# Finer unit widths, widest first, with aligned expert code and an earlier unit table, in a one-layer encoder block with a mixture of experts

### What is the reference?

```python
x = x + mixer(rmsnorm(x))                         # phases A and B of the kernel
x = x + cross_attention(rmsnorm(x), rmsnorm(mem)) # phases A and B
h = rmsnorm(x)
logits = h @ w_router + b_router                  # 32 experts
top_val, top_idx = top_k(logits, 4); gates = softmax(top_val)
for each expert e, for each token t routed to it:
    gu = h[t] @ w_gate_up[e] + b_gate_up[e]       # 1024 x 2048
    g = min(gu[::2], 7); lin = clip(gu[1::2], -7, 7)
    act = g * sigmoid(1.702 * g) * (lin + 1)
    out[t] += gate * (act @ w_down[e] + b_down[e])  # 1024 x 1024
```

### Which lines change?

1. `WIDTHS` is every 8 from 256 down to 64, 25 widths; nine of them (128 to 64) go in halves (`columns`: `n > P` for one piece). A smaller number now means a wider unit, so the table sorts the widest first.
2. PE's chain of `If` and loops is replaced. Each width's body is a block that starts on a multiple of 256 instructions (`addr_align`), reads the next unit's width at its start, and at its end compares that width with its own, the next narrower one and so on, and branches straight to the body.
3. The table, its constants and the bias transpositions move into phase B's end. Phase B's end also issues the first unit's list, its gather, and the first two of its six weight slots (the other four are issued at phase C's start).

The table's steps on DVE are those of lines 1534 to 1587 before, in the same order; only its comparison with the widths is turned round (`is_ge`).

```diff
-NARROW = (96, 112)
-WIDTHS = NARROW + tuple(range(P, UNIT + 1, 8))
+WIDTHS = tuple(range(UNIT, P // 2 - 1, -8))
+SECOND = [(c, n) for c, n in enumerate(WIDTHS) if n >= P]
...
+    def run(eng, steps, aside=None, when=TILES + LAGS - 1):
...
+            if aside and c == when:
+                aside()
             cycle(at(c))
...
@@ SP, end of phase B @@
+            def biases():
+                sp.wait_ge(sc_v[HEADS - 1], TILES)
...
+                sp.dma_start(m.rawg[:], rows_.rearrange("(r p) c -> p r c", p=P)).then_inc(raw_in, 16)
...
             sp.wait_ge(h3_out, 16 * TILES)
+            sp.wait_ge(tab_v, 1)
+            sp.wait_ge(m.idx_in, 16)
+            e = field_of(sp, m, 0, 0, E - 1)
+            for i in range(2):
+                expert_weights(sp, m, d, i, e).then_inc(m.c_w[i], 16)
...
@@ POOL, end of phase B @@
             pool.wait_ge(scat, 16 * TOPK * TILES)
             pool.wait_ge(pads, 16 * 2 * (PAD // P))
+            pool.wait_ge(h3_out, 16 * TILES)
+            pool.wait_ge(tab_v, 1)
+            slots_of(nc, m, d, 0, 16)
+            gather(nc, m, d, 0)
...
@@ PE, end of phase B @@
             def rank(i, tile):
                 pe.wait_ge(mask_v, tile.n)
+                if tile.last:
+                    pe.wait_ge(bias_v, 1)
+                    nc.tensor.matmul(att[:, 0:E], m.ones[:], m.seen[:], start=True, stop=False)
+                    nc.tensor.matmul(att[:, 0:E], m.ones[:], mask[:], start=False, stop=True).then_inc(cnt_mm, 1)
...
+            def biases():
+                pe.wait_ge(yaT_v, TILES)
+                pe.wait_ge(raw_in, 32)
+                for r in range(2):
+                    nc.tensor.transpose(att[:, r * P:(r + 1) * P], m.rawg[:, r, 0:2 * P:2], m.ident[:])
...
+                last.then_inc(braw_mm, 1)
...
@@ DVE, end of phase B @@
+            def biases():
+                dve.wait_ge(braw_mm, 1)
+                nc.vector.tensor_copy(m.bg[:], att[:, 0:2 * P])
+                nc.vector.tensor_scalar(m.bl[:], att[:, 512:512 + 2 * P], 1.0, None, ALU.add)
+                nc.vector.tensor_copy(m.bd[:], att[:, 1024:1024 + 2 * P]).then_inc(bias_v, 1)
+                dve.drain()
...
+            dve.wait_ge(cnt_mm, 1)
+            dve.wait_ge(t_consts, 6)
+            nc.vector.tensor_copy(m.cnt[:], att[:, 0:E])
...
+            nc.vector.tensor_scalar(m.fit[:], m.widths[:], many, None, ALU.is_ge)
...
+            nc.vector.tensor_copy(m.tab[:], att[0:1, 1536:1536 + FIELDS * P]).then_inc(tab_v, 1)
...
@@ SP, start of phase C @@
-            for i in range(SLOTS):
-                if i == 2:
-                    for b in range(UB):
-                        sp.wait_ge(xg_in[b], 16)
+            for b in range(UB):
+                sp.wait_ge(xg_in[b], 16)
+            for i in range(2, SLOTS):
                 expert_weights(sp, m, d, i, e).then_inc(w_in[i], 16)
...
@@ PE, phase C @@
             def columns(n):
-                return ((0, P),) if n >= P else ((0, HALF), (HALF, HALF))
+                return ((0, P),) if n > P else ((0, HALF), (HALF, HALF))
...
+            def go(width, own, following, name):
+                here = [(k, f"width{k}") for k in own] + [(following, f"on_{name}")] * (following < len(WIDTHS))
+                for k, body in here + [(k, f"width{k}") for k in range(following + 1, len(WIDTHS))]:
+                    pe.br_eq(width, k, on_true=body, on_false=f"{name}_not{k}")
+                    nc.switch_bb(f"{name}_not{k}")
+                pe.br("no_more")
+                if following < len(WIDTHS):
+                    nc.switch_bb(f"on_{name}", parent=entry)
+                    pe.addr_align(bass.FETCH_BLOCK_INSTRUCTIONS, offset=0, max_nops=0)
+                    pe.br(f"width{following}")
+            go(width_of(pe, 0), (), 0, "first")
             for c, n in enumerate(WIDTHS):
-                begin, end = units_upto(pe, c - 1), units_upto(pe, c)
-                with pe.If(begin < end):
-                    with pe.Fori(begin, end) as u:
...
-                        unit(n, u, u1, w1, (u2, w2))
+                with nc.body(f"width{c}", parent=entry, valid_engines=[pe.engine]):
...
+                    next_width = width_of(pe, u1)
+                    unit(n, u1, w1, (u2, w2), next_width)
+                    pe.reg_add(at, at, 1)
+                    pe.br_lt(at, count, on_true=f"again{c}", on_false="no_more")
+                    nc.switch_bb(f"again{c}")
+                    go(next_width, (c,), c + 1, f"past{c}")
+            nc.switch_bb("no_more", parent=entry)
             turn_last(n_units(pe) + 1)
```

More of the change, by code:

```diff
@@ L87, with by_width, field_of, slots_of @@
     pass
+def by_width(eng, width, some, body):
+    if len(some) == 1:
+        return body(some[0][1])
+    half = len(some) // 2
+    with eng.If(width < some[half][0]):
+        by_width(eng, width, some[:half], body)
+    with eng.Else():
+        by_width(eng, width, some[half:], body)
+def field_of(eng, m, field, unit, most):
+    return eng.value_load(m.tab[0:1, field * P:(field + 1) * P][:, bass.ds(unit, 1)], min_val=0, max_val=most)
+def slots_of(nc, m, d, unit, n):
+    pool = nc.gpsimd
+    first = field_of(pool, m, 1, unit, E * SEQ - UNIT)
+    pool.dma_start(m.idx[:], d.slots[bass.ds(first, UNIT), :].rearrange("(b p) c -> p b c", p=P)).then_inc(m.idx_in, 16)
+    pool.wait_ge(m.idx_in, n)
+def gather(nc, m, d, unit):
+    def some(b, n=P):
+        nc.gpsimd.indirect_dma_start(m.xg[0:n, b, :], None, d.h[:],
+                                     bass.IndirectOffsetOnAxis(ap=m.idx[0:n, b, 0:1], axis=0)).then_inc(m.xg_in[b], 16)
+    some(0)
+    width = field_of(nc.gpsimd, m, 2, unit, len(WIDTHS) - 1)
+    by_width(nc.gpsimd, width, SECOND, lambda n: some(1, max(n - P, FEW)))
 def lay_out(nc):
@@ new lines, in _ @@
+            nc.vector.tensor_tensor_scan(m.cum[:], m.one[:], m.nun[:], 0.0, ALU.mult, ALU.add)
+            dve.drain()
+            expert, before, many, first, width, key, rank = (m.tcol[:, i:i + 1] for i in range(7))
+            nc.vector.tensor_scalar(m.le[:], m.cum[:], m.row[:], None, ALU.is_le)
+            dve.drain()
+            nc.vector.reduce_sum(expert, m.le[:], AX_X)
+            nc.vector.tensor_tensor(m.tmp[:], m.le[:], m.nun[:], ALU.mult)
+            dve.drain()
+            nc.vector.reduce_sum(before, m.tmp[:], AX_X)
@@ L1541, in _ @@
-            nc.vector.tensor_tensor_scan(cum[:], one[:], nun[:], 0.0, ALU.mult, ALU.add)
-            dve.drain()
-            expert, before, many, first, width, key, rank = (tcol[:, i:i + 1] for i in range(7))
-            nc.vector.tensor_scalar(le[:], cum[:], row[:], None, ALU.is_le)
-            dve.drain()
-            nc.vector.reduce_sum(expert, le[:], AX_X)
-            nc.vector.tensor_tensor(tmp[:], le[:], nun[:], ALU.mult)
-            dve.drain()
-            nc.vector.reduce_sum(before, tmp[:], AX_X)
```

324 lines of the change are left out of this document (148 added, 176 removed).

### Where does the old version spend its time?

The page is one execution under the profiler, slowest core; times in us unless marked ns, Lnnn a source line. Parts: engine busy times, 40 slices in busy tenths (PEclk is TensorE's granted clock), DMA queues, the critical chain, the costliest instruction groups (busy, mean ns, idle before and its releaser), DMA issues.

```text
span 2660.7 us, 54322 instructions
## 1 busy us (share of the span) xinstructions
PE 2434.2 (91%) x22047; PEld 2129.7 (80%) x22048; DVE 931.3 (35%) x2550; ACT 589.8 (22%) x1425; POOL 269.5 (10%) x328
## 2 busy tenths in 40 slices
PE   7999996899999739998887999999999999999975
PEld 4777773566665429997887999999999998999975
DVE  1232323344443324553433434434333332322211
ACT  2121211333333203322122122221221121111101
POOL 0000001011111011111101101111011000100000
PEclk9999997999999859998998999999999999999987
DMA  8400005000100149999887888888888776766520
GB/s 298 63 8 16 0 1 208 24 33 32 52 36 32 40 177 376 369 369 359 276 282 275 280 290 293 293 285 281 271 280 261 260 260 206 236 219 231 183 54 16
DMA packets 239936, 500.43 MB, mean 188 GB/s; under 512 B 16768, under 2 KB 19352, under 8 KB 239792
## 3 DMA queue, kind: packets, MB, share of 16 engines
q1 hardware_dynamic: 223568, 452.90, 47.3%
q0 software_dynamic: 16224, 45.34, 8.3%
HBM read 460.58 MB, written 33.42 MB: 186 GB/s over the span
## 4 chain that ended last, share of the span: by engine, by line
PE 59%; issue 4%; DMA 1%; DVE 0%; POOLq 0%; POOL 0%; DVEq 0%; ACT 0%; ACTq 0%
PE c_gu L1424 37%; PE c_gu L1444 18%; PE c_y L1398 2%; PE c_tr L1391 2%; DMA idx<-slots 0%; DMA xg<-h_rows,idx 0%; POOL out L1315 0%; PE c_tr L1384 0%; POOLq L1236 0%; DVE xT L1599 0%; DVE c_y L1530 0%; PE c_y L1380 0%; DVE y L1607 0%; POOLq L1244 0%; PE c_y L1372 0%
## 5 line engine op out<-in xcount | busy, mean ns | idle before, releaser
L1424 PE MATMUL c_gu<-xT,w 128*64 128x96 f32 (+10 forms) x11264 | 993.1, 277 | 77.5 <-issue 77.5
L1424 PEld LDWEIGHTS c_gu<-xT,w 128*64 128x64 f32 (+1 forms) x11264 | 981.0, 168 | 84.7 <-issue 84.0
L1444 PE MATMUL c_gu<-aT,w 128*64 128x96 f32 (+10 forms) x5632 | 492.5, 273 | 0.8 <-issue 0.8
L1444 PEld LDWEIGHTS c_gu<-aT,w 128*64 128x64 f32 (+1 forms) x5632 | 476.9, 161 | 7.3 <-issue 5.0
L1517 ACT ACTIVATE sg<-g 128x256 f32<-128x256 f32 x256 | 106.7, 417 | 943.3 <-DVE g L1620 943.3
L1607 DVE TENSOR_SCALAR y<-c_y,cur 128x512 f32<-128x512 f32 x128 | 93.3, 749 | 620.8 <-PE c_y L1398 620.1
L1620 DVE TENSOR_SCALAR g<-c_gu,bg 128x256 f32<-128x256 f32 x256 | 123.9, 484 | 397.7 <-PE c_gu L1424 390.5
L1522 ACT ACTIVATE yT<-c_gu,bd 128x256 f32<-128x256 f32 x256 | 121.2, 473 | 333.0 <-PE c_gu L1444 333.0
L310 PE MATMUL a_cv<-hT,w_in_sb 128*128 128x128 f32 x1536 | 176.6, 277 | 1.3 <-DVE hT L469 1.3
L310 PEld LDWEIGHTS a_cv<-hT,w_in_sb 128*128 128x128 f32 x1536 | 175.2, 194 | 1.6 <-DVE hT L469 1.6
L1311 POOL DMA_INDIRECT xg<-h_rows,idx x66 | 63.5, 962 | 833.6 <-PE c_tr L1391 766.4
(11 more groups left out here) (266 smaller groups left out, 1834.0 us busy)
## 6 DMA issues: line engine op xcount, KB each, us to landing
w<-in_w_gate_up SPq DMA_DIRECT2D x128, 2048.0 KB, 9.7
w<-in_w_down SPq DMA_DIRECT2D x64, 2048.0 KB, 9.3
xin<-in_x SPq DMA_DIRECT2D x16, 512.0 KB, 3.8
w_in_sb<-in_w_in SPq DMA_DIRECT2D x1, 6144.0 KB, 18.0
w_xkv_sb<-in_w_xkv SPq DMA_DIRECT2D x2, 2048.0 KB, 14.0
w_in_sb<-in_w_in SPq DMA_DIRECT2D x1, 4096.0 KB, 30.0
w_out_sb<-in_w_out SPq DMA_DIRECT2D x1, 4096.0 KB, 25.8
xin<-xin SPq DMA_DIRECT2D x8, 512.0 KB, 2.9
```

What stands on the lines that cost most here:

```text
L1424: last = nc.tensor.matmul(gup[at:at + m_, j % 4, half * UNIT:half * UNIT + n], w[i][:, k, c + 2 * at + half:c + 2 * (at + m_):2], xT[:, k, ...
L1444: last = nc.tensor.matmul(gup[at:at + m_, i % 4, 0:n], w[s_][:, k, c + at:c + at + m_], aT[:, k, 0:n], start=(k == 0), stop=(k == FS - 1))
```

### How long did it take before?

| what | value |
|---|---|
| median of three runs | 2663.58 us (2660.28 to 2664.13) |
| profiled execution's own time | 2662.29 us |
| its span, first to last instruction | 2660.7 us |
| around the span | 1.6 us |
| PE busy, share of the span | 2434.2 us, 91% |
| PEld / DVE / ACT / POOL busy | 2129.7 / 931.3 / 589.8 / 269.5 us |
| mean granted PE clock | 0.954 of full |
| phase C, first expert matmul to the end | 984 to 2660.7 us |
| longest idle of PE put down to "issue" | 77.5 us ahead of gate/up matmuls, 12.5 us ahead of `turn_last` |
| instruction queue q8 | 124 packets, 2.03 MB |

### What was expected?

PE, 91% of the span, bounds the kernel, its expert-phase idle being waits for code. Terms -58.3 - 15.1 - 11.0 - 50.0 - 1.8 + 47.3 - 11 - 0.5 = -100.4 us gave 2562 us; 8-in-10 range 2515 to 2602.

### What happened to the run time?

The edit saved 3.7% of the run time.

The changed kernel takes 2563.19 us (median of four runs, 2562.31 to 2564.06), the kernel before 2662.69 in the same comparison: a ratio of 0.9627, 95% interval 0.9611 to 0.9644. It was forecast at 2562 us. The total was met, but three terms of the sum (the far jumps, the code pieces of the narrow units, the head of phase C) were off by 5 to 10 us each, in both directions. A "return" is PE's step back to the start of the same body, a "join" its step into the next body; a "piece" is 256 instructions of code.

What follows compares the result with a forecast made beforehand.

Steps and rivals of the forecast that it cites:

- Step 1: Width 112: aligned bodies remove the five stalled returns and their slow matmuls, -58.3 us; other half-width returns cost nothing.
- Step 2: Jumps over empty widths: 37.6 us before, three at 7.5 after, -15.1; idle ahead of the last transpositions 12.5 to 1.5, -11.0.
- step 7: End of the kernel: the last scatter has 8 rows instead of 104, -0.5 us, at most -2.
- Step 3: Units of 128 and less: finer widths in halves cut PE time from 690.2 to 640.2 us, -50.0.
- Step 4: First unit, now 232: starting at the low clock costs 2.7 us, where the first unit was 4.5 over before, -1.8.
- Step 5: Narrow units: PE uses code faster than it comes, 5.8 us a piece, +47.3; bounds nothing to +78.
- rival B: Narrow units: a piece takes 6.4 us and the clock falls in the gaps, +30, 2592 us; chance 0.17.
- the forecast's own signs: Profile after: units of 88, 80 and the first 72 take 36 to 42 us each.
- Rival A: Narrow units: the wait for code is hidden and weights add +3, 2518 us; units 30 us or less; chance 0.20.
- C: Half-width returns: alignment misses and all eight stall at 11.7 us each, +93, 2655 us; chance 0.08.
- D: Padding branch drops held code: returns stall and joins wait for a neighbour's first piece, +184, 2746 us; chance 0.03.
- Step 6: Head of phase C: earlier table, list and gathers bring the first expert matmul to 973 us, -11; bounds -4 and -17.

Runs made afterwards that it cites:

- Run 1: The kernel before, with only the two half-width loops (96 and 112) starting on a piece boundary: 2611.46 us, ratio 0.9806.
- run 5: The changed kernel, but from the second unit on each weight slot loads only the first half of its rows: 2525.53 us, one run.
- run 9: The changed kernel, aligned only ahead of widths 256, 128, 112 and 72, first two weight slots issued in phase C: 2549.68 us, ratio 0.9578.
- Run 4: The changed kernel with the first two weight slots issued at phase C's start: 2562.47 us, ratio 0.9625.

### Why was the prediction right, and where not?

The forecast of the total, the sign of each step and the two main mechanisms (places in the code, code in single pieces) held. Three sizes did not: the far jumps, the price of a piece and the head. For the jumps the cause of the miss is in part open.

**Step 1, aligned bodies (-58.3): right.** Run 1 has it by itself, at -58.0 over the six units of 112. The eight returns that were to cost nothing cost 0.23 to 0.70 us each, 3.2 in all. (In the page before, slice 22 stands at 7 tenths beside the three with 8; all four lie in these stalls, between 1197 and 1463 us.)

**Step 2, far jumps (-15.1) and the tail (-11.0): the jumps were priced too high.** Three at 7.5 us were 22.5. The entries into 200, 184 and 152 in the changed kernel:

```profile
1061.84 5.68 PE L1522 MATMUL c_gu<-xT,w 128*128 128x200 f32 x32 [3.02 <-issue]
1133.46 5.25 PE L1522 MATMUL c_gu<-xT,w 128*128 128x184 f32 x32 [2.88 <-issue]
1382.78 7.11 PE L1522 MATMUL c_gu<-xT,w 128*128 128x152 f32 x32 [3.33 <-issue]
```

The idle time is 3.0, 2.9 and 3.3 us, and only at 152 are the first 32 matmuls slow (7.11 for 4.30), so the three cost 12.4 in all. That is 10 us better. The failed term is the 7.5 us a jump, taken over from 200 before: 4.9 of idle and 2.6 slow. Two things differ there. In the kernel before the jump also led through the chain of `If`, and more traffic was on the queues. The stretches of idle time ahead of 168 and 200 before, and then ahead of 200, 184 and 152 in the changed kernel (columns as in rows 3):

```profile
2199.90:2204.90 5.00, 0.04 (x1) 0.00 (x0) 0.00 (x0) 1.76 (x2) 0.00 (x0) 0.76 0.83 265
2455.50:2460.40 4.90, 0.03 (x2) 0.04 (x1) 0.00 (x0) 1.76 (x2) 0.00 (x0) 0.80 0.83 264
...
1058.80:1061.80 3.00, 0.03 (x1) 0.00 (x0) 0.00 (x0) 1.76 (x2) 0.00 (x0) 1.00 0.51 145
1130.60:1133.50 2.90, 0.04 (x1) 0.05 (x1) 0.00 (x0) 1.76 (x2) 0.00 (x0) 1.00 0.56 145
1379.40:1382.80 3.40, 0.07 (x2) 0.03 (x1) 0.00 (x0) 1.76 (x2) 0.00 (x0) 0.81 0.58 185
```

With 265 GB/s the wait was 4.9 us, with 145 to 185 it is 3. Over one empty width the chain and the traffic can each explain that, and no run separates them: in run 5 the traffic at the three jumps is 130 to 178 GB/s, hardly less, and the waits are 2.7, 3.1 and 3.4. Over three empty widths the chain does cost: 17.6 us into 232 before, at a mean of 125 GB/s, against 3.0 into 200 now. A wait of 3 us mostly did not bring the clock down with it either. The tail's idle time fell from 12.53 to 0.68 us against 1.5 kept, the transpositions behind it from 1.94 to 1.09, and the end behind the last scatter's issue by 2.4 (12.6 to 10.2), where step 7 had taken 0.5 and 2 at most. No run changed the tail alone.

**Step 3, widths (-50.0): right in its mechanism, too cheap at 64.** 128 ran at 55.2 ns a matmul for 55.1. In run 5, where little waits for code, PE's busy time is 35.6 us at 96 for 35.4 priced, 33.3 at 88 for 32.9, 30.9 at 80 for 30.3, 28.2 at 72 for 27.7, and 27.2 at 64 for 25.2. In the changed kernel most of this lies behind the wait for code. The matmuls themselves keep to the line down to 72 (31.8 ns for 31.7) and leave it at 64, 30.7 ns for 28.4 (last section): 768 of them make 1.8 of the 2.0 us there.

**Step 4, first unit: held.** The first 32 matmuls of 232 took 8.74 us, 2.45 over; 2.7 was taken.

**Step 5, code pieces (+47.3): mechanism right, price of a piece too low.** The six narrow units took 229.7 us, 8.4 more than the 221.3 forecast. The delay was 6.2 to 6.3 us a piece (the same in run 9) where I took 5.8, from 112's stall, and the first pass of 96 had shown 6.3; seven at 6.25 are 43.8, which is what 88 and 80 took. After gaps of 4.5 to 5.4 us the clock was 0.50 at three unit starts. Both were rival B, whose conditions came about at a quarter of its price. By the forecast's own signs 88 and 80, at 43.0 and 44.3 us, lie past its 36 to 42. From 128 to 96 the joins cost a little less than they should (5.5 us of idle for 7.1); the eleven units of 128 to 104 took 471.7 us (1844.67 to 2316.32) against 468.5, since their returns (2.5) and some 0.2 us that each lies over its price (2.2) outweigh that. Rival A fell for this kernel: its units were to take 30 us or less. C and D fell: no return stalled, and no neighbour's first piece cost 7.5 us.

A page of the Trainium skill, "Runtime: NRT & Kernel Launch", section "Instruction fetch mechanics", calls the crossing of a boundary mostly hidden. The wide half agrees (0.0 us of idle ahead of 136, 144 and 176). The narrow half does not: 35.5 us of idle from 96 to 64, all of it "issue". What separates them, by the times here, is whether PE needs longer for a piece (14 us in the wide bodies, 6.4 at 112, 4.0 at 64) than the piece needs to come (6.2).

**Step 6, head (-11): gave -6.3.** Up to the table it went as drawn or better (`sloti` at 934.9 for 937.0, the table's end at 945.1 for 947, the list landed at 949 for 952). The failed step is "two gathers to 955.5": the second landed at 961.0, since the weights that the change issues early were beside it. I had said that the weights wait for the list, and had not asked what they then run beside. Run 4 takes them away and has the -10.7. The barrier behind the gathers cost 3.6 us where 5.4 was taken, and from phase C's start to the first matmul it was 13.0 for 12.

So -100.4 and -99.1 are close because the jumps gave 10 us more than forecast and the tail 3, the narrow units 10 less and the head 5. That the total agrees is luck in part, and no evidence for the terms; the stretches are.

### What carries over to other kernels?

Unrolled code for every case has a price that the instruction queue sets, not the engine: divide an engine's time for a body by its pieces, and where that falls under the pace at which pieces arrive (here one in 6.2 us beside some 320 GB/s of traffic, one in at most 4.6 beside some 230), the specialised body can cost more than the general one whose code is still held (43.0 us for 88 columns against 36.1 for 96). Put what repeats where it fits, and leave out the gaps between bodies that run once. Work that is issued early to be out of the way runs beside something: ask what, and whether a barrier waits for it.

### What did the runs show of the hardware that I had not expected?

Instruction pieces kept one pace over a whole stretch of narrow units, one every 6.2 us, with every body aligned (307 to 354 GB/s of all traffic in the first passes) and with few aligned (327). With the traffic at 229 GB/s they came 4.6 us apart.

Below 72 moving columns a matmul of 64 weight columns no longer gets faster by the line. In run 5, the unit of width 64:

```profile
2479.38 2.14 PE L1522 MATMUL c_gu<-xT,w 128*64 128x64 f32 x64 [1.26 <-issue]
...
2482.47 9.46 PE L1522 MATMUL c_gu<-xT,w 128*64 128x64 f32 x308
```

9.46/308 = 30.7 ns, where the prediction's line through 96 and 112 gives 28.4. At 72 it was 14.23/448 = 31.8, and the line gives 31.7.

Idle time before a body does not always bring the clock down with it. Behind 3.0 us at 200 the clock was 1.00 and the first 32 matmuls were at their clean pace; behind 3.3 us at 152, and behind 4.9 us at 80, the clock was 0.50 for the four microseconds read there.
